# Feed-forward pairs by seven half-width block products in place of eight

**Profiler page.** One profiled execution on the slowest core, in us unless ns is written; L12 is line 12 of the kernel. 1 busy time (PEld: TensorE's weight loads), 2 busy tenths in 40 slices (PEclk: granted clock), 3 DMA queues, 4 the chain that ended last, 5 costly groups with the idle time before them and its releaser, 6 DMA issues.

```text
span 2166.5 us, 28422 instructions
## 1 busy us (share of the span) xinstructions
PE 2125.5 (98%) x9960; PEld 1761.5 (81%) x9960; DVE 1182.4 (55%) x1981; ACT 894.9 (41%) x1542; POOL 462.9 (21%) x359
## 2 busy tenths in 40 slices
PE   8999999999999999999998999999999999999997
PEld 6788888888888888888886888888877888888886
DVE  5466764544442264443268777788768335444324
ACT  4345664422231152223133467676656324222212
POOL 2011344211110032220015601111165413111000
PEclk9999999999999999999999999999999999999999
DMA  4212235323333323333334422222263432333331
GB/s 170 78 54 68 87 125 174 97 89 96 97 97 116 96 80 97 97 97 107 97 101 138 125 69 69 84 74 75 87 213 137 180 97 88 97 97 97 111 96 65
DMA packets 66505, 222.91 MB, mean 103 GB/s; under 512 B 7312, under 2 KB 7568, under 8 KB 66032
## 3 DMA queue, kind: packets, MB, share of 16 engines
q1 hardware_dynamic: 51120, 182.08, 26.4%
q10 hardware_dynamic: 11712, 27.27, 3.4%
q0 software_dynamic: 3584, 12.39, 1.7%
HBM read 202.31 MB, written 18.87 MB: 102 GB/s over the span
## 4 chain that ended last, share of the span: by engine, by line
PE 86%; DVE 7%; POOL 2%; ACT 2%; issue 2%; DMA 1%; DVEq 0%; SPq 0%; POOLq 0%; ACTq 0%
PE bank L177 25%; PE bank L179 25%; PE bank L178 25%; PE bank L183 3%; PE bank L184 3%; POOL hid L543 2%; PE bank L1889 2%; DVE w_lo L151 1%; DMA w_raw<-stream 1%; DVE gn_r L2491 1%; DVE xn_lo L458 1%; PE bank L679 1%; PE bank L905 1%; POOL hid L1238 1%; DVE squares L226 0%
## 5 line engine op out<-in xcount | busy, mean ns | idle before, releaser
L151 DVE TENSOR_TENSOR w_lo<-w_raw,w_hi 128x1024 fp32r<-128x1024 f32 x337 | 458.6, 1364 | 529.4 <-ACT w_hi L146 527.0
L177 PE MATMUL bank<-xn_hi,w_hi 128*128 128x512 f32 x1624 | 647.2, 399 | 9.0 <-DVE w_lo L151 8.9
L179 PE MATMUL bank<-xn_hi,w_lo 128*128 128x512 f32 x1624 | 634.6, 391 | 0.0
L178 PE MATMUL bank<-xn_lo,w_hi 128*128 128x512 f32 x1624 | 634.3, 391 | 0.0
L146 ACT ACTIVATE w_hi<-w_raw 128x1024 fp32r<-128x1024 f32 x337 | 353.2, 1051 | 374.4 <-PE bank L179 251.2
L177 PEld LDWEIGHTS bank<-xn_hi,w_hi 128*128 128x128 f32 x1624 | 306.4, 189 | 72.6 <-DVE w_lo L151 9.7
L179 PEld LDWEIGHTS bank<-xn_hi,w_lo 128*128 128x128 f32 x1624 | 305.7, 188 | 64.9
L178 PEld LDWEIGHTS bank<-xn_lo,w_hi 128*128 128x128 f32 x1624 | 306.1, 188 | 62.4 <-issue 2.6
L549 POOL TENSOR_TENSOR h_lo<-hid,h_hi 128x512 f32 (+1 forms) x66 | 85.5, 1295 | 564.7 <-ACT h_hi L409 564.7
L177 PE MATMUL bank<-h_hi,w_hi 128*128 (+1 forms) x528 | 205.8, 390 | 0.0
L179 PE MATMUL bank<-h_hi,w_lo 128*128 (+1 forms) x528 | 205.4, 389 | 0.0
(11 more groups left out here) (414 smaller groups left out, 3121.6 us busy)
## 6 DMA issues: line engine op xcount, KB each, us to landing
w_raw<-stream SPq DMA_DIRECT2D x337, 512.0 KB, 3.6
spill_g<-gate_out ACTq DMA_DIRECT2D x16, 256.0 KB, 2.0
m_more<-spill_g POOLq DMA_DIRECT2D x3, 1024.0 KB, 11.8
x<-xt SPq DMA_DIRECT2D x4, 512.0 KB, 6.6
x<-xt ACTq DMA_DIRECT2D x1, 2048.0 KB, 9.1
spill_x<-x ACTq DMA_DIRECT2D x1, 2048.0 KB, 6.7
spill_ga<-ga_out ACTq DMA_DIRECT2D x8, 256.0 KB, 2.0
spill_rv_hi<-rv_hi_out ACTq DMA_DIRECT2D x8, 256.0 KB, 2.4
```

The source lines that it names most:

```text
L151: nc.vector.tensor_tensor(w_lo[:, slot, :], w_raw[:, slot % 2, :], w_hi[:, slot, :], ALU.subtract).then_inc(split_lo, 1)
L177: nc.tensor.matmul(to, a_hi, b_hi, start=start, stop=False, skip_group_check=True)
L178: nc.tensor.matmul(to, a_hi, b_lo, start=False, stop=False, skip_group_check=True)
L179: return nc.tensor.matmul(to, a_lo, b_hi, start=False, stop=stop, skip_group_check=True)
```

**Starting point.**

| what | before |
|---|---|
| median of three runs | 2167.95 us |
| the profiled execution's own time | 2168.29 us |
| its span, first to last instruction | 2166.5 us |
| TensorE busy (matmul) | 2125.5 us, 98% of the span |
| TensorE weight loads | 1761.5 us, 81% |
| VectorE | 1182.4 us, 55% |
| ScalarE | 894.9 us, 41% |
| GpSimd | 462.9 us, 21% |
| mean granted TensorE clock | 0.991 |
| moved by DMA | 222.91 MB, mean 103 GB/s |

**Reference program.**

```
def swiglu(xn, w_gate, w_up, w_down):          # xn: 512 x 1024 (RMS-normed)
    return (jax.nn.silu(xn @ w_gate) * (xn @ w_up)) @ w_down
# w_gate, w_up: 1024 x 2816;  w_down: 2816 x 1024
```

**Modification.** In each of the nine bodies the first pair (one gate and one up tile) is taken as a 2x2 block product: the two tiles by two halves of the features, times two halves of the features by two halves of the tokens. It is done with seven block products in a row, each 4 slices x 3 matmuls of 256 tokens. The sums of weight blocks (`s_raw`) come from GpSimd, which loads the two raw chunks a second time by its own DMA queue (`raw_of`), and are split by ScalarE and VectorE; the sums of the activations (`t_raw`) are made once for a feed-forward, during its first eight chunks, from a scaled copy of x. Partial sums go from PSUM to SBUF (`snaps`, ScalarE) and are added by VectorE. The second pair follows as two whole chunks. The split of the hidden tile for the down projection moves out of the body into the down loop (`down_hi`, `down_lo`).

```diff
+        FIRST_BODY = 2
+        BODIES = FT // 2 - FIRST_BODY
+        C1, C3, C2, C4 = range(4)
+        S2, S1, S3, S4 = range(4)
+        S_AT = ((0, 0), (1, 1), (1, 0), (0, 1))
...
+                def block(to, a_hi, a_lo, b_hi, b_lo, start=True, stop=True):
+                    for k in range(HT):
+                        w = slice(k * P, (k + 1) * P)
+                        last = mm3(to, a_hi[:, w], a_lo[:, w], b_hi[:, k, :], b_lo[:, k, :], start and k == 0,
+                                   stop and k == HT - 1)
+                    return last
...
+                lower, upper, left, right = slice(0, HT), slice(HT, KT), slice(0, H), slice(H, S)
+                a1, a2 = slice(0, HT * P), slice(HT * P, KT * P)
+                to_x, to_y, to_z, to_w = (banks[n][:, 0:H] for n in (0, 1, 4, 5))
+                pe.wait_ge(c["lo"], c0["lo"] + 4)
+                with pe.Fori(FIRST_BODY, FT // 2) as i:
+                    gate = ready(pe, first_in, 0, i, N_IN)
+                    pe.wait_ge(s["product"], 2 * i + (b + 1))
+                    block(to_x, w_hi[:, gate, a1], w_lo[:, gate, a1], xn_hi[:, lower, left], xn_lo[:, lower, left],
+                          stop=False).then_inc(m["scaled"], 1)
+                    block(to_y, w_hi[:, gate, a2], w_lo[:, gate, a2], xn_hi[:, upper, left], xn_lo[:, upper, left]
+                          ).then_inc(used, 1)
+                    up = ready(pe, first_in, 1, i, N_IN)
+                    block(to_w, w_hi[:, up, a2], w_lo[:, up, a2], t_hi[:, C4], t_lo[:, C4]).then_inc(used, 1)
+
+                    pe.wait_ge(c["lo"], part_made("lo", i, 1))
+                    pe.wait_ge(c["gate"], snapped(i, 1))
+                    block(to_x, s_hi[:, S2], s_lo[:, S2], t_hi[:, C2], t_lo[:, C2], False, False).then_inc(m["scaled"], 1)
+                    pe.wait_ge(c["lo"], part_made("lo", i, 2))
+                    block(to_z, s_hi[:, S1], s_lo[:, S1], t_hi[:, C1], t_lo[:, C1], stop=False).then_inc(m["scaled"], 1)
+                    pe.wait_ge(c["lo"], part_made("lo", i, 4))
+                    pe.wait_ge(c["gate"], snapped(i, 3))
+                    block(to_x, s_hi[:, S3], s_lo[:, S3], t_hi[:, C3], t_lo[:, C3], False).then_inc(m["scaled"], 1)
+                    pe.wait_ge(c["gate"], snapped(i, 4))
+                    block(to_z, s_hi[:, S4], s_lo[:, S4], xn_hi[:, upper, right], xn_lo[:, upper, right], False
+                          ).then_inc(m["scaled"], 1)
+                    plain = ready(pe, first_in, 2, i, N_IN)
+                    pe.wait_ge(s["product"], 2 * i + (b + 2))
+                    tile_chunk(plain, banks[2][:], xn_hi, xn_lo).then_inc(used, 1)
+                    slot = ready(pe, first_in, 3, i, N_IN)
+                    tile_chunk(slot, banks[3][:], xn_hi, xn_lo).then_inc(used, 1)
...
+                def t_high(n, order):
+                    act.wait_ge(c["sum"], c0["sum"] + order + 1)
+                    nc.scalar.activation(t_hi[:, n], t_raw[:, n], ACT.Copy).then_inc(c["hi"], 1)
+
+                def s_high(n, i):
+                    act.wait_ge(c["sum"], summed(i))
+                    nc.scalar.activation(s_hi[:, n], s_of(n), ACT.Copy).then_inc(c["hi"], 1)
+
+                def snap(n, bank, i):
+                    nc.scalar.activation(snaps[:, n], banks[bank][:, 0:H], ACT.Copy).then_inc(c["gate"], 1)
...
+                with act.Fori(FIRST_BODY, FT // 2) as i:
+                    ahead(high_part, act, first_in, 0, i, N_IN)
+                    act.wait_ge(c["gated"], combined(i, 0))
+                    act.wait_ge(m["scaled"], multiplied(i, 1))
+                    snap(0, 0, i)
+                    s_high(S2, i)
+                    s_high(S1, i)
+                    finished(act, first_in, 1, i, N_IN)
+                    snap(1, 5, i)
+                    ahead(high_part, act, first_in, 1, i, N_IN)
+                    s_high(S3, i)
+                    s_high(S4, i)
+                    act.wait_ge(m["scaled"], multiplied(i, 2))
+                    snap(2, 0, i)
+                    act.wait_ge(m["scaled"], multiplied(i, 3))
+                    snap(3, 4, i)
+                    ahead(high_part, act, first_in, 2, i, N_IN)
+                    silu_of(0, 4 * i + (2 * b + 1))
+                    ahead(high_part, act, first_in, 3, i, N_IN)
+                    silu_of(1, 4 * i + (2 * b + 3))
...
+                def down_high(j, k):
+                    act.wait_ge(s["product"], k + (b + 3))
+                    nc.scalar.activation(down_hi[:, j % 4, :], h[:, bass.ds(k * S, S)], ACT.Copy).then_inc(s["hi"], 1)
...
+                def gated(to, t, scaled, silus):
+                    dve.wait_ge(s["scaled"], scaled)
+                    dve.wait_ge(s["silu"], silus)
+                    nc.vector.tensor_tensor(to, silu[t][:], to, ALU.mult).then_inc(s["product"], 1)
+
+                def t_low(n):
+                    dve.wait_ge(c["hi"], c0["hi"] + n + 1)
+                    nc.vector.tensor_tensor(t_lo[:, n], t_raw[:, n], t_hi[:, n], ALU.subtract).then_inc(c["lo"], 1)
+
+                def s_low(n, i):
+                    dve.wait_ge(c["hi"], part_made("hi", i, n + 1))
+                    nc.vector.tensor_tensor(s_lo[:, n], s_of(n), s_hi[:, n], ALU.subtract).then_inc(c["lo"], 1)
+
+                def joined(to, bank, n):
+                    nc.vector.tensor_tensor(to, banks[bank][:, 0:H], snaps[:, n], ALU.add).then_inc(c["gated"], 1)
...
+                with dve.Fori(FIRST_BODY, FT // 2) as i:
+                    ahead(low_part, dve, first_in, 0, i, N_IN)
+                    s_low(S2, i)
+                    s_low(S1, i)
+                    dve.wait_ge(s["product"], 2 * i + (b + 2))
+                    finished(dve, first_in, 0, i, N_IN)
+                    dve.wait_ge(c["gate"], snapped(i, 1))
+                    joined(silu[0][:, 0:H], 1, 0)
+                    ahead(low_part, dve, first_in, 1, i, N_IN)
+                    s_low(S3, i)
+                    s_low(S4, i)
+                    ahead(low_part, dve, first_in, 2, i, N_IN)
+                    dve.wait_ge(m["scaled"], multiplied(i, 5))
+                    dve.wait_ge(c["gate"], snapped(i, 4))
+                    joined(silu[0][:, H:S], 4, 2)
+                    dve.wait_ge(c["gated"], combined(i, 2))
+                    nc.vector.tensor_tensor(silu[0][:], silu[0][:], norm_r[:], ALU.mult).then_inc(s["scaled"], 1)
+                    joined(h_tile(i, 0, 0), 0, 1)
+                    joined(h_tile(i, 0, 1), 0, 3)
+                    dve.wait_ge(c["gated"], combined(i, 4))
+                    nc.vector.tensor_tensor(h_tile(i, 0), h_tile(i, 0), norm_r[:], ALU.mult).then_inc(s["scaled"], 1)
+                    gated(h_tile(i, 0), 0, 4 * i + (2 * b + 2), 2 * i + (b + 1))
+                    ahead(low_part, dve, first_in, 3, i, N_IN)
+                    finished(dve, first_in, 2, i, N_IN)
+                    normed(silu[1][:], 2, 0)
+                    finished(dve, first_in, 3, i, N_IN)
+                    normed(h_tile(i, 1), 3, 0)
+                    gated(h_tile(i, 1), 1, 4 * i + (2 * b + 4), 2 * i + (b + 2))
...
+                def raw_of(first):
+                    for g in range(2):
+                        pool.dma_start(s_raw[:, g].rearrange("p h w -> p (h w)"), stream[first + g]).then_inc(gates_in[g], 16)
+
+                def sums(i):
+                    for g in range(2):
+                        pool.wait_ge(gates_in[g], 16 * i + (gates_loaded[g] + 16 * (1 - FIRST_BODY)))
+                    a11, a12, a21, a22 = (s_raw[:, g, half, :] for g in range(2) for half in range(2))
+                    nc.gpsimd.tensor_tensor(a22, a21, a22, ALU.add).then_inc(c["sum"], 1)
+                    nc.gpsimd.tensor_tensor(a21, a11, a21, ALU.subtract).then_inc(c["sum"], 1)
+                    pool.wait_ge(c["sum"], summed(i, 2))
+                    nc.gpsimd.tensor_tensor(a11, a22, a11, ALU.subtract).then_inc(c["sum"], 1)
+                    pool.wait_ge(c["sum"], summed(i, 3))
+                    nc.gpsimd.tensor_tensor(a12, a12, a11, ALU.subtract).then_inc(c["sum"], 1)
+
+                def next_raw(i):
+                    pool.wait_ge(c["lo"], part_made("lo", i, 4))
+                    raw_of(4 * i + (first_in + 4))
...
+                with pool.Fori(FIRST_BODY + (KT - 1 if joint else 0), FT // 2 - 1) as i:
+                    next_raw(i)
+                    sums(i + 1)
...
```

More of the change, by code:

```diff
@@ L117, in build_program @@
         squares = sb("squares", [P, 4, S], F32, N0)
[L119 to L122, removed]
+        H = S // 2
+        HT = KT // 2
+        h = sb("h", [P, FT * S], F32, A0)
+        scaled_x = sb("scaled_x", [P, KT, S], F32, A0 + 12 * K)
+        t_raw = sb("t_raw", [P, 4, HT, H], F32, A0 + 28 * K)
+        t_hi = sb("t_hi", [P, 4, HT, H], F32R, A0 + 44 * K)
+        t_lo = sb("t_lo", [P, 4, HT, H], F32R, A0 + 60 * K)
+        down_hi = sb("down_hi", [P, 4, S], F32R, A0 + 60 * K)
```

(139 more changed lines are left out.)

**Forecast.** It took TensorE, which never waits in the loop, as the bound: 0.85 us saved against about 1.3 us of wait makes a body about 0.5 us longer, 27 bodies about 14 us: 2182 us, 8 in 10 between 2160 and 2198.

**After the run.** Run time went up by 1.6%.

The changed kernel takes 2204.61 us (median of 4 runs, 2199.47 to 2205.45); the kernel before took 2168.12 us beside it (4 runs, 2167.79 to 2168.52). The ratio is 1.0165, 95% interval [1.0151, 1.018]: about 36 us slower.

What follows compares the result with a forecast made beforehand.

Steps and rivals of the forecast that it cites:

- Half-width matmuls cost more than half: First pair in a loop body: 0.1195 us each against 0.227, so 10.9 us becomes 10.0, saving only 0.85 us a body.
- The sixth block waits for the low sums behind the chunk ahead: Loop body: sixth block could start at 7.2 us, but its low sums end at 8.5, so TensorE waits about 1.3 us.
- The preparation of the activation sums lies beside the first eight chunks.: Before each feed-forward's loop: this work was said to fit beside the first eight chunks; no time was given for it.

**Why the prediction was wrong.**

It forecast slower, 2182 us with a range of 2160 to 2198, and the kernel took 2204.6 us. The direction and the loop were right; a cost of 18 us outside the loop was put at zero.

- **Half-width matmuls cost more than half.** It took 0.1195 us for a 256-wide matmul against 0.227 for a 512-wide one, so that seven products for eight save 0.85 us a body. In the changed loop the pace is 0.119 us, and with the wait removed a body takes 20.98 us for 21.76: 0.78 us saved. This held. The Trainium skill, "TensorE: Matmul & The Clock Gate", section "Back-to-back issue gap", gives for the gap of a single matmul 262 cycles at 256 columns and 518 at 512; at 2.4 GHz that is, as an estimate, 109 and 216 ns. The rows here are about 10 ns longer at either width.
- **The sixth block waits for the low sums behind the chunk ahead.** It forecast 1.3 us a body on that chain (ScalarE's snapshot, the high part of the chunk ahead, its low part, then the two low sums). The wait was there in all 27 bodies, and with the sums served first a body got 1.32 us shorter. A body was 0.55 us longer than before where 0.5 was forecast: 15 us of the loss, in place of 14. This held.
- **"The preparation of the activation sums lies beside the first eight chunks."** This is the step that failed. No duration was worked out for it, so it was a term put at nothing. The work does lie beside TensorE's chunks, but it does not end in time: the loop started 5.7, 6.6 and 5.7 us late in the three feed-forwards, 18 us in all. VectorE's operations that read two operands in SBUF stretched beside GpSimd's sums, a chunk's low part from 1.22 to 2.83 us and a product from 0.69 to 2.13, 7.9 us over the first eight chunks, and ScalarE's 5.0 us of scaled x put the first silu and with it VectorE's queue 2 us back. Of these 10 us VectorE could absorb about 4 (an estimate: the loop was 5.7 us late). With GpSimd's activation sums cut to a sixteenth the kernel took 2185.2 us in one run, 19 us less, and the loop began 0.6 us late; with scaled x alone moved ahead of ScalarE's wait for the sum of squares it took 2192.1 us, 12.6 us less, and the loop began 2.1 us late. The two gains overlap: stretch and wait fill the same queue.
- The warning was in the trace of before: in the loop the low part took 1.23 us by itself and 1.58 us where it met GpSimd's `h_lo`. There too it ends 1.09 us behind GpSimd's operation (496.67 and 495.58). The prediction used the shorter figure, rightly for the loop, and did not ask where it would meet GpSimd for longer.

```profile
494.29 1.29 POOL L549 TENSOR_TENSOR h_lo<-hid,h_hi 128x512 f32 x1 [9.48 <-ACT h_hi L409]
495.09 1.58 DVE L151 TENSOR_TENSOR w_lo<-w_raw,w_hi 128x1024 fp32r<-128x1024 f32 x1 [1.74 <-ACT w_hi L146]
```

The main cause of the outcome, then: waits that the new order puts on TensorE, 27 x 1.32 us = 35.6 us in the loop, against 27 x 0.78 = 21 us of matmul time saved, and 18 us before the loop that VectorE, slowed by GpSimd's sums and kept waiting by ScalarE's scaled x, adds. 35.6 - 21 + 18 = 33 us of the 36. With the last two weight sums served ahead of the next chunk, and nothing else changed, the kernel took 2167.6 us, 37.0 us less. With that order and the early scaled x together the same seven-product scheme takes 2153.4 us, a ratio of 0.9933 [0.9917, 0.995] to the kernel before: the scheme pays, the order of the engines around it did not.

The Trainium skill, "SBUF — State Buffer", section "Who interferes with whom", says that VectorE contends with a GpSimd instruction that reads SBUF when both of VectorE's inputs are in SBUF, and not, outside its two-port modes, when at most one is. The trace agrees: 1.22 to 2.83 us for the former, 0.68 us throughout for what reads a PSUM bank and one SBUF operand. The same page of the Trainium skill, section "SBUF: two separate sides", says that whichever starts first holds the shared ports for the whole instruction and the other is blocked. The trace agrees where VectorE came second: the low part that started at 434.76 us, in the middle of a GpSimd sum, ended 1.09 us behind that sum, against 1.22 us for a low part by itself.

What stays open: some 2.5 us of the 36 lie in stages that the change left alone. In the profiles of three kernels whose code up to there is the same the first sum of squares lay at 421.8, 423.5 and 424.5 us, so single profiles differ by as much; the cause was not followed further.

**What to carry to other kernels.**

When a change trades matmuls for additions, count the extra operations on VectorE and GpSimd where they meet, at the durations the trace shows for meetings, and not only in the steady loop: what is done once, ahead of a loop, delays the loop on the engine that was busy there already. In a body whose blocks depend on each other through other engines, let those engines serve what the next block needs before what the next chunk needs; here that order alone was worth 37 us. A saving of 0.78 us in 21.76 leaves no room for a single wait of 1 us.

**What the runs showed that was not expected.**

After TensorE's wait of 2.2 us before the seventh chunk, the granted clock was 0.55 of full speed from 441 to 444 us in the profile of the changed kernel, between its two levels of 1.2 and 2.4 GHz over that stretch. In the kernel with only the loop reordered, after a wait of 2.23 us in the same place, it was 1.00 throughout. Both began the loop 31.2 us behind the sum of squares: the slow stretch was covered by the wait for `t_lo`, 1.57 us in the one and 3.07 us in the other, and cost nothing there. It is not always covered. In the second feed-forward of the kernel with only the loop reordered the wait before the loop was 2.43 us, the granted clock of the loop's first matmuls was 0.50 from 817 to 819 us, and the loop took 190.8 us where it took 188.9 in the first and third. In the first feed-forward the longer wait of 3.07 us in that place was followed by 1.00.
